# The opening of a decoder layer: two column blocks of x loaded alone, first weights in quarters, squares added to one chunk

### What is the reference?

```python
x = x + 0.5 * SwiGLU_1(RMSNorm(x))          # FFN 1: D_MODEL 1024, D_FF 2816
z = RMSNorm(x) @ W_mix_in                   # columns: pool | B | C | h_conv
x = x + concat(pool_mix(z), B * conv3(C * h_conv)) @ W_mix_out
x = x + CrossAttn(RMSNorm(x), memory K/V)   # 4 heads, 256 memory tokens
x = x + 0.5 * SwiGLU_2(RMSNorm(x))
y = RMSNorm(x)
# RMSNorm(x) = x * rsqrt(mean(x*x) + 1e-6) * g
# outputs: y of both groups, the new pool and conv states, the prompt's memory K and V
```

### What does the change do?

The whole of x's blocks 0 and 1 is loaded first, with no turns; then weight blocks 0, 1 and 2 in quarters (two chunks each), and x's blocks 2 to 4 when most of weight block 2 is in. The first cell is `wide` over column blocks 0 and 1 together (8 banks), the next one `wide` over weight block 1 and column block 0; the other cells come in halves (16 matmuls, one gate), in a new order. In FFN 1's opening blocks 3 and 4 get folded squares. `fold` gains a fourth addition that leaves one chunk, so a folded sum is one matmul instead of two; in the output projections it comes one unit later.

```diff
--- before.py
+++ after.py
@@ -80,7 +80,7 @@
             elif i:
                 if o == 1:
                     yield ("fold", nxt, order[i - 1])
-                if o == 3:
+                if o == 4:
                     yield ("nrm", nxt, order[i - 1])
         yield ("sq", nxt, s)
         if (nxt, s) == (nxt, order[-1]) and nxt != "fin":
@@ -89,27 +89,40 @@
 
 
 
-CELLS = [(0, 0), (0, 1), (1, 0), (1, 1), (0, 2), (1, 2), (2, 0), (2, 1), (2, 2)] + [(b, s) for s in (3, 4) for b in range(3)]
-SUMS = {(0, 0): 1, (1, 0): 2, (1, 2): 3, (2, 1): 4}
+CELLS = [(b, s, h) for b, s in ((1, 1), (2, 0), (2, 1), (0, 2), (1, 2), (2, 2)) + tuple((b, s) for s in (3, 4) for b in range(3))
+         for h in range(2)]
+SUMS = {(2, 1, 0): 2, (1, 2, 0): 3, (2, 2, 0): 4}
 
 
 def first_steps():
-    yield ("sq", "f1", 0)
-    yield ("nrm", "f1", 0)
+    for s in range(2):
+        yield ("sq", "f1", s)
+        yield ("nrm", "f1", s)
+    for b, subs in ((0, (0, 1)), (1, (0,))):
+        yield ("wide", b, subs)
+        for s in subs:
+            for h in range(2):
+                yield ("gate", b, s, h)
     for cell in CELLS:
         if cell in SUMS:
             yield ("sq", "f1", SUMS[cell])
-        if cell == (2, 3):
+        if cell == (2, 3, 0):
             yield ("kvsq",)
-        if cell == (0, 4):
+        if cell == (0, 4, 0):
             yield ("kvn",)
-        yield ("cell",) + cell
-
-        if cell == (0, 0):
-            yield ("nrm", "f1", 1)
+        if cell[:2] == (0, 2):
+
+            if cell[2] == 0:
+                yield ("wide", 0, (2,))
+        else:
+            yield ("cell",) + cell
         yield ("gate",) + cell
-        if cell in SUMS and cell != (0, 0):
+        if cell in SUMS and SUMS[cell] > 2:
+            yield ("fold", "f1", SUMS[cell])
+        elif cell in SUMS:
             yield ("nrm", "f1", SUMS[cell])
+        elif cell[:2] + (0,) in SUMS and cell[:2] != (2, 1):
+            yield ("nrm", "f1", SUMS[cell[:2] + (0,)])
 
 
 def ffn_steps(f):
@@ -399,7 +412,7 @@
     init_in = Tally(sem("dma_init"), 16)
     w_in = [Tally(sem(f"dma_w{i}"), 16) for i in range(4)]
     x_in = {(i, q): Tally(sem(f"dma_x{i}_{q}"), 16) for i in range(5) for q in range(4)}
-    wh_in = [Tally(sem(f"dma_w{i}_half"), 16) for i in range(2)]
+    wq_in = {(i, q): Tally(sem(f"dma_w{i}_{q}"), 16) for i in range(3) for q in range(4)}
     gains_in = Tally(sem("dma_gains"), 16)
     mem_in = Tally(sem("dma_mem"), 16)
     k_in = [Tally(sem(f"dma_k{i}"), 16) for i in range(2)]
@@ -409,7 +422,7 @@
     st_st = Tally(sem("dma_states_out"), 16)
     y_st = Tally(sem("dma_y_out"), 16)
     tallies = [group, act_out, dve_out, sq_made, folded, act_ln, rstd_made, h_made, act_copy, dve_step, mixed, const_made, kv_made,
-               init_in, gains_in, mem_in, st_in, kv_st, st_st, y_st] + w_in + wh_in + list(x_in.values()) + k_in + v_in
+               init_in, gains_in, mem_in, st_in, kv_st, st_st, y_st] + w_in + list(wq_in.values()) + list(x_in.values()) + k_in + v_in
 
     banks, rstds, sgs = Slots(), Slots(), Slots()
 
@@ -441,8 +454,7 @@
             return ps[banks.next(pe, 8, freed_by, key)]
 
         def ones_sum(key, n):
-
-            b = ps[banks.take(pe, 0, act_ln, ("nrm",) + key)] if key == ("f1", 1) else take(("nrm",) + key, act_ln)
+            b = take(("nrm",) + key, act_ln)
             pe.wait_ge(const_made, "ones")
             for k in range(8):
                 if k % 2 == 0:
@@ -453,12 +465,10 @@
         def folded_sum(key, n):
             b = take(("nrm",) + key, act_ln)
             pe.wait_ge(folded, key)
-            for k in range(2):
-                ins = t.matmul(b[:, 0:n], lhsT=ones1[:], rhs=sq[:, k, 0:n], start=(k == 0), stop=(k == 1))
-            ins.then_inc(*group.mark(("nrm",) + key))
+            t.matmul(b[:, 0:n], lhsT=ones1[:], rhs=sq[:, 0, 0:n], start=True, stop=True).then_inc(*group.mark(("nrm",) + key))
 
         def norm_sum(stage, s):
-            if stage == "f1" or (stage == "fin" and s in ORDER_END[-3:]):
+            if (stage == "f1" and s < 3) or (stage == "fin" and s in ORDER_END[-3:]):
                 ones_sum((stage, s), NS[s])
             else:
                 folded_sum((stage, s), NS[s])
@@ -467,8 +477,8 @@
 
             b = take(key, freed_by)
             n = NS[s]
-            if blk < 2:
-                pe.wait_ge(wh_in[blk], "half")
+            for q in range(4 if blk < 3 else 0):
+                pe.wait_ge(wq_in[blk, q], (blk, q))
             pe.wait_ge(w_in[blk % 4], blk)
             for k in range(n_k):
                 if normed and k % 2 == 0:
@@ -483,27 +493,25 @@
             pe.wait_ge(dve_out, ("u", f, ti, kh - 1, HALF_OF.get(s, s)))
             unit(("fo", f, ti, s, o), dve_out, B_OUT[f, ti, o // 4], (o % 4) * 128, U, s, n_k=kh)
 
-        def wide_cell(s):
-
-            keys = [("gu"[u % 2], 1, 0, u // 2, s) for u in range(4)]
-            bs = [take(key, dve_out if u % 2 else act_out) for u, key in enumerate(keys)]
-            n = NS[s]
-            for k in range(8):
-                if k == 0:
-                    pe.wait_ge(wh_in[0], "half")
-                elif k == 4:
-                    pe.wait_ge(w_in[0], 0)
-                if k % 2 == 0:
-                    pe.wait_ge(h_made, ("f1", s, k // 2))
-                for u in range(4):
-                    ins = t.matmul(bs[u][:, 0:n], lhsT=wsl[0][:, k * 512 + u * 128:k * 512 + (u + 1) * 128],
-                                   rhs=hT[:, k, C0[s]:C0[s] + n], start=(k == 0), stop=(k == 7))
-                    if k == 7:
-                        ins.then_inc(*group.mark(keys[u]))
-
-        def cell(bi, s):
-            for u in range(4):
-                unit(("gu"[u % 2], 1, 0, bi * 2 + u // 2, s), dve_out if u % 2 else act_out, B_IN[1, 0, bi], u * 128, hT, s, ("f1", s))
+        def wide(bi, subs):
+
+            keys = {s: [("gu"[u % 2], 1, 0, bi * 2 + u // 2, s) for u in range(4)] for s in subs}
+            bs = {s: [take(key, dve_out if u % 2 else act_out) for u, key in enumerate(keys[s])] for s in subs}
+            for q in range(4):
+                pe.wait_ge(wq_in[bi, q], (bi, q))
+                for s in subs:
+                    pe.wait_ge(h_made, ("f1", s, q))
+                    n = NS[s]
+                    for k in (2 * q, 2 * q + 1):
+                        for u in range(4):
+                            ins = t.matmul(bs[s][u][:, 0:n], lhsT=wsl[bi][:, k * 512 + u * 128:k * 512 + (u + 1) * 128],
+                                           rhs=hT[:, k, C0[s]:C0[s] + n], start=(k == 0), stop=(k == 7))
+                            if k == 7:
+                                ins.then_inc(*group.mark(keys[s][u]))
+
+        def cell(bi, s, h):
+            for u in (2 * h, 2 * h + 1):
+                unit(("gu"[u % 2], 1, 0, bi * 2 + h, s), dve_out if u % 2 else act_out, B_IN[1, 0, bi], u * 128, hT, s, ("f1", s))
 
         def memory_keys():
             for c in range(8):
@@ -533,11 +541,10 @@
             for step in ffn_steps(f):
                 if step[0] == "nrm":
                     norm_sum(*step[1:])
+                elif step[0] == "wide":
+                    wide(*step[1:])
                 elif step[0] == "cell":
-                    if step[1] == 0 and step[2] < 2:
-                        wide_cell(step[2])
-                    else:
-                        cell(*step[1:])
+                    cell(*step[1:])
                 elif step[0] == "kvn":
                     ones_sum(("kv",), 256)
                 elif step[0] == "xk":
@@ -736,8 +743,8 @@
                     if u % 2 == 0:
                         gate(f, ti, bi * 2 + u // 2, s)
                 elif step[0] == "gate":
-                    for u in range(2):
-                        gate(1, 0, step[1] * 2 + u, step[2])
+                    _, bi, s, half = step
+                    gate(1, 0, bi * 2 + half, s)
 
         def conv_gate(s, j):
             n = NS[s]
@@ -894,7 +901,10 @@
                 v.tensor_tensor(out=sq[:, to:to + 2, 0:n], in0=sq[:, to:to + 2, 0:n], in1=sq[:, of:of + 2, 0:n],
                                 op=ALU.add).then_inc(*dve_step.mark(("fold", stage, s, q)))
             dve.wait_ge(dve_step, ("fold", stage, s, 3))
-            v.tensor_tensor(out=sq[:, 0:2, 0:n], in0=sq[:, 0:2, 0:n], in1=sq[:, 4:6, 0:n], op=ALU.add).then_inc(*folded.mark(key))
+            v.tensor_tensor(out=sq[:, 0:2, 0:n], in0=sq[:, 0:2, 0:n], in1=sq[:, 4:6, 0:n],
+                            op=ALU.add).then_inc(*dve_step.mark(("fold", stage, s, 4)))
+            dve.wait_ge(dve_step, ("fold", stage, s, 4))
+            v.tensor_tensor(out=sq[:, 0, 0:n], in0=sq[:, 0, 0:n], in1=sq[:, 1, 0:n], op=ALU.add).then_inc(*folded.mark(key))
 
         def memory_norm():
             r = rstd_of(("kv", 3))
@@ -967,8 +977,8 @@
                     if u % 2:
                         gated(f, ti, bi * 2 + u // 2, s)
                 elif step[0] == "gate":
-                    for u in range(2):
```

(25 more changed lines are left out.)

### Where does the old version spend its time?

One profiled execution on the slowest core, in us unless ns is written; L12 is line 12 of the kernel. 1 busy time (PEld: TensorE's weight loads), 2 busy tenths in 40 slices (PEclk: granted clock), 3 DMA queues, 4 the chain that ended last, 5 costly groups with the idle time before them and its releaser, 6 DMA issues.

```text
span 1390.4 us, 21514 instructions; the slowest of 8 cores (1385.9 to 1390.4 us)
## 1 busy us (share of the span) xinstructions
PE 1356.7 (98%) x7898; PEld 731.5 (53%) x7900; DVE 597.0 (43%) x1091; ACT 369.1 (27%) x717; POOL 43.6 (3%) x86
## 2 busy tenths in 40 slices
PE   5999999999999999999999999999999999999997
PEld 1555555555555555555555555555555555555555
DVE  3344512234222288877762257822432224322277
ACT  3541011100111245334344554411011110011133
POOL 0000000000000000000001110000000000000000
PEclk9999999999999999999999999999999999999999
DMA  8804262110812203004616787311131120311024
GB/s 181 218 5 84 44 119 51 31 31 2 151 31 46 46 25 62 17 1 76 108 31 107 128 146 137 54 24 31 31 61 31 31 55 7 61 31 31 1 87 172
DMA packets 22020, 89.88 MB, mean 65 GB/s; under 512 B 3872, under 2 KB 7456, under 8 KB 16160
## 3 DMA queue, kind: packets, MB, share of 16 engines
q0 software_dynamic: 11808, 66.07, 27.6%
q1 hardware_dynamic: 9968, 22.43, 4.9%
q10 hardware_dynamic: 144, 0.02, 0.0%
HBM read 142.97 MB, written 11.60 MB: 111 GB/s over the span
## 4 chain that ended last, share of the span: by engine, by line
PE 90%; DMA 4%; DVE 4%; issue 1%; ACT 1%; POOL 0%; DVEq 0%; SPq 0%; ACTq 0%; POOLq 0%
PE ps L476 85%; DMA wsl<-wts 2%; DVE hT L883 1%; DMA Z<-cv 1%; DVE xT L883 1%; DMA xT<-x 1%; DVE xT L915 1%; PE ps L611 1%; PE ps L600 1%; PE ps L499 1%; PE ps L527 0%; PE ps L457 0%; PE ps L450 0%; PE ps L642 0%; PE ps L592 0%
## 5 line engine op out<-in xcount | busy, mean ns | idle before, releaser
L476 PE MATMUL ps<-hT,wsl 128*128 128x440 bf16 (+1 forms) x4736 | 878.3, 348 | 1.7 <-DMA wsl<-wts 1.1
L476 PEld LDWEIGHTS ps<-hT,wsl 128*128 128x128 bf16 x4736 | 461.8, 98 | 407.2 <-issue 2.8
L476 PE MATMUL ps<-U,wsl 128*128 128x440 bf16 (+2 forms) x2144 | 386.0, 342 | 0.1
L937 DVE TENSOR_TENSOR U<-ps,sg 128x440 bf16<-128x440 f32 (+1 forms) x220 | 133.9, 611 | 473.0 <-PE ps L476 467.9
L476 PEld LDWEIGHTS ps<-U,wsl 128*128 128x128 bf16 x2144 | 208.4, 98 | 174.7 <-issue 0.5
L714 ACT ACTIVATE sg<-ps 128x440 f32<-128x440 f32 (+1 forms) x220 | 116.8, 533 | 588.7 <-PE ps L476 574.5
L915 DVE SCALAR_TENSOR_TENSOR xT<-ps,xT 128x440 f32<-128x440 f32 (+2 forms) x248 | 144.5, 595 | 128.4 <-PE ps L476 127.4
L883 DVE SCALAR_TENSOR_TENSOR hT<-xT,gains_sb,rstd 128x440 bf16<-128x440 f32 (+1 forms) x160 | 95.2, 666 | 57.9 <-ACT rstd L707 57.9
L691 ACT ACTIVATE sq<-xT 128x880 bf16<-128x880 f32 (+2 forms) x104 | 90.0, 894 | 103.8 <-DVE xT L915 57.9
L1155 POOL DMA_DIRECT2D wsl<-wts x46 | 24.3, 529 | 1060.3 <-PE ps L476 882.0
L923 DVE TENSOR_TENSOR xT<-ps,xT 128x440 f32<-128x440 f32 (+1 forms) x80 | 46.0, 604 | 13.8 <-PE ps L476 13.4
(11 more groups left out here) (70 smaller groups left out, 362.0 us busy)
## 6 DMA issues: line engine op xcount, KB each, us to landing
wsl<-wts POOLq DMA_DIRECT2D x42, 1024.0 KB, 9.9
Z<-ck POOLq DMA_DIRECT2D x16, 512.0 KB, 6.8
Z<-cv POOLq DMA_DIRECT2D x16, 512.0 KB, 9.4
xT<-x SPq DMA_DIRECT2D x16, 440.0 KB, 5.9
y<-xT SPq DMA_DIRECT2D x8, 880.0 KB, 3.6
wsl<-wts POOLq DMA_DIRECT2D x4, 768.0 KB, 8.0
wsl<-wts POOLq DMA_DIRECT2D x4, 512.0 KB, 8.8
xT<-x SPq DMA_DIRECT2D x4, 416.0 KB, 6.7
```

Source lines behind the costliest of these rows:

```text
L476: ins = t.matmul(b[:, 0:n], lhsT=wsl[blk % 4][:, k * 512 + col:k * 512 + col + 128], rhs=rhs[:, k, C0[s]:C0[s] + n], start=(k == 0), stop= ...
L937: v.tensor_tensor(out=U[:, jl, c0:c0 + n], in0=bank(key)[:, 0:n], in1=sg[sgs.index.get(key, 0)][:, 0:n], op=ALU.mult).then_inc(*dve_out.ma ...
```

### What were the times without the change?

| | |
|---|---|
| time, median of 3 runs | 1392.66 us (1392.12 to 1393.75) |
| the profiled execution: time / span of its slowest core | 1392.21 / 1390.4 us |
| TensorE (PE) matmuls, busy | 1356.7 us, 98% |
| VectorE (DVE) busy | 597.0 us, 43% |
| ScalarE (ACT) busy | 369.1 us, 27% |
| PE busy from 0 to 16.40 us / granted clock | 3.35 us / 1.00 |
| PE busy from 16.40 to 38.70 us / granted clock | 18.36 of 22.30 us / 0.85 |
| PE busy from 38.70 to 110.00 us / granted clock | 70.68 of 71.30 us / 1.00 |
| PE busy from 1300.00 to 1390.40 us / granted clock | 80.13 of 90.40 us / 0.96 |
| Silu of one column block (mean) / product of gate and up (mean) | 533 ns / 611 ns |

### What happened to the run time?

About level: a run takes 0.31% more time than it did.

The changed kernel takes 1397.70 us (median, 1397.14 to 1398.03) beside 1392.97 us for the kernel before: ratio 1.0031, 95% interval 1.0020 to 1.0042, so 4.3 us (2.8 to 5.9) slower. The ratio uses fast runs only, while the median of the kernel before also has one slow run (1556.73 us) in it. The forecast was 1390.8 us, the range ended at 1395.5.

A forecast was written before the change was run, and what follows sets the result against it. TensorE, busy 98% of the span, was taken as the bound: its work and the waits it cannot hide. Loading -4.0, sums -5.9, fold waits +6.5, clock and last norms +1.5 made -1.9 us: 1390.8 us, range 1385.5 to 1395.5.

The forecast's parts named there:

- eighteen folded sums: Folded sums on TensorE: each loses one matmul of about 0.18 us, 3.3 us gained in all.
- The waits for the opening's folds: FFN 1's opening: TensorE waits about 4.5 us for block 4's sum and 2 us for block 3's, 6.5 us lost.
- all lower clocks and the last norms together: A lower clock after the opening's fold waits, and a later end of the last norms, may cost 1.5 us.
- The opening's loading: Opening: earlier column blocks and weights gain some 4.5 us, of which 0.5 goes to a wait at block 2's norm: -4.0.
- The joint cell: Opening: with the first weight quarter in by about 18 us, it runs from 18 to about 32, slow only at its start.
- the release of the joint cell's banks: Opening, after the joint cell: freeing banks for the next cell costs about 1.5 us.
- the wait at block 2's norm: Opening: a wait there takes 0.5 us of the 4.5 us gained by loading.
- The start that was to be beaten: Opening of the kernel before: the point after the two wide cells was reached at 38.9 us.
- The numbers given (32 us and 1.5 against 38.9): Opening: joint cell's end at about 32 us, 1.5 us to free banks, same point before at 38.9; gain put at 4.5.
- the two slow first cells of the kernel before: Opening: wide cells take 8.31 and 8.46 us, where full clock takes 5.79; the clock was said to fall twice.
- 14 matmuls less: Opening, blocks 3 and 4: two sums of eight matmuls lose seven each, 2.6 us gained.
- Its way to the other side: Opening: weight quarters land 4 us late and the clock falls after the long wait, about 1396 us; slower by over 0.2%: 0.22.

### Why was the prediction wrong?

**The outcome and its main cause.** A change that was forecast to take 1390.8 us took 1397.7: 4.3 us more than the kernel before, where 1.9 less was forecast. Words used here: a sum is the matmul (or matmuls) with a matrix of ones that adds a column block's squares for a norm; a fold is the additions on VectorE that first bring eight chunks of squares down to two, or now to one; a cell is 32 matmuls of one weight block and one column block; the memory norm's sum is a mark early in the program, at about 101 us, which both kernels reach after the same cells.

The main cause of the time is one sum in the opening. With column block 4's sum moved one cell later, and nothing else, the changed kernel took 1390.2 us, 1.9 less than the kernel before: 6.3 us won. At its place in the change TensorE waits 4.91 us for it, because its fold stands on VectorE behind the eight multiplies of block 3's norm (4.79 us) and behind a product that needs a Silu, and TensorE has only one cell, 6.1 us, between the two sums; then about 1.6 us go to the lower clock. This wait was forecast. The main cause of the miss is another: eighteen folded sums that were to gain 3.3 us lost 1.8.

**The waits for the opening's folds (forecast 6.5 us): right.** The prediction read the chain from durations: sum to first multiply, multiplies, product, fold. It gave 4.5 us for block 4 and 2 for block 3; the trace has 4.91 and 1.41, so two small errors cancel in part. The chain had a second branch of nearly equal length that the prediction left out for block 4: squares (3.40), a table load (1.28) and the Silu, which ended 0.2 us after the multiplies.

The Trainium skill, page "ScalarE: Activation LUTs", section "What ACT_TABLE_LOAD costs", puts the load itself at about 1283 ns; the trace agrees (1.28 us). Its further 1380 ns of drain for every switch does not show around this load, which starts 0.02 us after the squares' end (83.23) and whose next instruction starts 0.01 us after its end.

**What such a wait costs besides (forecast 1.5 us for all lower clocks and the last norms together): too small.** The clock after block 4's sum alone cost 1.6 us (granted clock 0.76 from 88.20 to 95.00 us, where the kernel before has 1.00). The wait of 2.27 us at the mixing norm's last sum brought 0.72 from 543 to 549 us, where the kernel before has 1.00 too. It cost 1.7 us, on all eight cores: 135.9 us to the first sum in the next output projection, against 134.2 on cores with the same wait whose clock stays up.

**Eighteen folded sums that lose a matmul each (forecast -3.3 us): the step that failed most.** The matmuls are gone, but the time is not. The kernel before with this part of the change alone was 1.8 us slower (ratio 1.0013, 0.6 to 3.1 us), and with the sums left at their place 2.4 us slower (1.0017, 1.3 to 3.6), a term off by 5 us. The prediction counted the sums as work of an engine that is 98% busy and checked the fold's new length only in the opening. Elsewhere the sums already stood at the end of the fold: in the kernel before, three waited for it, 2.0 us in all, and 13 of the 18 started within 0.39 us of its end. The fourth addition takes 0.39 us on VectorE and ends the fold 0.49 us later, and it saves 0.18 on TensorE, so wherever the sum waits for the fold the trade loses. Putting the sum a unit later hides the addition in the output projections (12.08 us from sum to sum instead of 12.26), but pushes the norm's multiplies back, and what follows them on VectorE then holds TensorE: 2.27 us instead of 0.81 at the mixing norm's last sum, and in attention 1.92 and 0.64 us in place of three waits of 1.8 in all. What was forecast as a gain with no price on VectorE was a move of work onto a chain that was already the last to arrive.

**The opening's loading (forecast -4.0 us with its new wait): right in direction, sized too large.** With the loading changed alone, and sums and folds as before, the kernel gained 2.2 us (ratio 0.9984, 0.8 to 3.5 us), of which only 1.0 shows at the memory norm's sum (median of the cores); where the rest arises is not shown. The joint cell, the first one, over two column blocks at once, was expected from 18 to 32 us. It took 13.8 us on the slowest core, as forecast, but started at 19.3 to 22.5 us on the eight cores. On four of them it waited for its first weight quarter (on the slowest core asked for at 15.73 us, when half of column block 1 was in, the cell started at 22.49). On the other four it started 0.4 us after ScalarE's Ln of block 1's sum:

```profile
19.27 14.25 PE L507 MATMUL ps<-hT,wsl 128*128 128x416 bf16 x64 [0.99 <-ACT rstd L712]
```

The joint cell takes all eight banks, also that of block 1's sum, which stands in front of it on TensorE and whose bank is free when the Ln has read it. So weights at 18 us would not have been enough: block 1's squares, its sum and that Ln, which the prediction left out of the joint cell's start, end at 18.9 to 21.0 us on the eight cores. The squares in front of them came late too: all eight quarters of x were issued at once, and block 0's squares waited for transfers 2.4 us in all (median of the cores) where they waited 1.4 before. Which transfer held which was not measured by itself.

The other terms of the opening: the release of the joint cell's banks took 1.32 us (forecast 1.5), and the wait at block 2's norm is 1.18 us where it was 0.62, so 0.56 more (forecast 0.5). The start that was to be beaten was read on the core that was slowest before, whose memory norm's sum came at 102.8 us, while the median core had 101.5. Two readings were off as well. The numbers given (32 us and 1.5 against 38.9) make 5.4 us, not the 4.5 stated. And of the two slow first cells of the kernel before only the second has a fall of the clock in it (on its slowest core); the first runs slow from its start (0.35 us a matmul) and gets faster on the way.

**The sum.** Parts as measured: loading -2.2, fold outside the opening +1.8, and in the opening 14 matmuls less (-2.6), waits of 1.41 and 4.91, clock 1.6: +4.9 us, beside 4.3 (2.8 to 5.9) for the whole. The clock at the mixing norm is in the +1.8 only in part: with the fold alone it fell there on two of eight cores. The prediction's list of causes was nearly complete; the sign came from the folds. Its way to the other side, about 1396 us if the weights land 4 us late and the clock falls after the long wait, came close to 1397.7 by luck: both happened in part, but it still had the eighteen sums as a gain.

**What stays open.** From the mixing norm's last sum to the first sum in the next output projection it is 135.9 us on all eight cores of the changed kernel (135.8 on one), and 134.2 us on seven of eight (135.8 on one) with block 4's sum a cell later, with the same wait of 2.27 us in front on all of them. So the clock fell there on all cores in one and on one in the other; what decides it was not tried. Nor was another order on VectorE, with the fold ahead of the multiplies.

### What carries over to other kernels?

Before moving work from a busy engine to an idle one, look at the path between them: how long before the busy engine needs the result is it ready? Here 13 of 18 sums came within 0.39 us of their fold's end, and a fold that ends 0.49 us later made all 13 wait, however idle VectorE (43% busy) is by the page. A shift that hides one wait must be followed to the next consumer in that engine's queue. And two reductions that share a buffer and an engine's queue need as much independent work between them as the whole chain from one to the next: here the chain takes 11.2 us and the work between them 6.1.

### What did the hardware show beyond the forecast?

A wait of 4.91 us in the middle of dense matmuls was followed by a granted clock of 0.76 in the next 7 us on core 1, and the clock fell there on all eight cores; waits of 1.2 to 1.4 us in the same opening were not followed by slower matmuls (32 in 6.11 us behind the wait of 1.41, the full rate). Behind waits of 2.27 us, at the mixing norm's last sum, it went both ways: the clock fell on all eight cores of the changed kernel, on two of eight in the kernel before with the longer fold and the later sums, and on one of eight with block 4's sum a cell later. So it fell on all eight cores on which it had fallen after block 4's sum as well, and on three of the sixteen others.

With block 4's sum a cell later, two cores of the same execution had this wait at 537 to 540 us. Their windows behind it, first core 1, then core 5 (from and to, length, then busy us and instructions of PE, PEld, DVE, ACT and POOL, then the granted clock, DMA share, GB/s):

```profile
540.00:546.00 6.00, 6.00 (x36) 3.33 (x34) 4.02 (x12) 4.29 (x15) 0.00 (x0) 1.00 0.35 71
```

```profile
540.00:546.00 6.00, 5.95 (x25) 3.04 (x26) 4.00 (x11) 4.30 (x16) 0.00 (x0) 0.72 0.35 72
```

One keeps the full clock, the other has 0.72 and 11 matmuls less in the same 6 us. The second core was the slowest of that execution (1390.4 us, where the other seven had 1383.7 to 1387.2).
